# At most two pairs of weight slots in flight: a second wait before each weight transfer

### What is the reference?

```python
h   = rms_norm(x, norm_mix_pre)
z   = h @ w_in                      # columns split among four mixers
y_a = gmlp_mixer(...) @ a_w_out     # and y_b, y_c, y_d likewise
merged = sum(sigmoid(h @ w_gate[i] + b_gate[i]) * y_i)
x   = x + rms_norm(merged @ w_o, norm_mix_post)
gu  = rms_norm(x, norm_ffn_pre) @ w_ffn_in
f   = (silu(gu[..., :D_FF]) * gu[..., D_FF:]) @ w_ffn_out
x   = x + rms_norm(f, norm_ffn_post)
```

### What was edited?

A constant `IN_FLIGHT = 2` is added. From the third group on, SyncE waits for two things ahead of an issue: that the places in the ring are free, as before, and that the group two places ahead in the stream has landed, by that group's `landed` semaphore and the value that it reaches then.

```diff
 TAIL = (1, 1)
+IN_FLIGHT = 2
...
-            for s, n, _ in groups:
+            for g, (s, n, _) in enumerate(groups):
                 if s + n > RING:
 
                     sp.wait_ge(slot_done, s + n - RING)
+                if g >= IN_FLIGHT:
+
+                    first, _, value = groups[g - IN_FLIGHT]
+                    sp.wait_ge(landed[first % RING], value)
                 at = s % RING
                 rows_in = w[s * P:(s + n) * P, :].rearrange("(p q) m -> p q m", q=n)
                 if s < len(stream) - 1:
```

### What did one profiled run look like?

One profiled execution on the slowest core, in us unless ns is written; L12 is line 12 of the kernel. 1 busy time (PEld: TensorE's weight loads), 2 busy tenths in 40 slices (PEclk: granted clock), 3 DMA queues, 4 the chain that ended last, 5 costly groups with the idle time before them and its releaser, 6 DMA issues.

```text
span 791.7 us, 6107 instructions; the slowest of 8 cores (788.9 to 791.7 us)
## 1 busy us (share of the span) xinstructions
PE 601.8 (76%) x2633; PEld 235.2 (30%) x2633; DVE 128.2 (16%) x295; ACT 88.5 (11%) x158; POOL 3.2 (0%) x9
## 2 busy tenths in 40 slices
PE   2999998878878876686888776776677666766667
PEld 2454432222222221222233232432233232313235
DVE  3019430210040013004611001010000000000101
ACT  2001241110010010012121001010000000000111
POOL 1000000000000000000000000000000000000000
PEclk9999997777887899989779999899789999999988
DMA  8999999999999999999999999999999999999993
GB/s 241 344 342 346 344 342 345 344 339 343 344 347 340 348 341 346 346 341 344 348 345 338 342 346 345 346 344 349 344 345 344 345 335 344 341 339 347 345 337 124
DMA packets 20328, 265.61 MB, mean 336 GB/s; under 512 B 2415, under 2 KB 2863, under 8 KB 4173
## 3 DMA queue, kind: packets, MB, share of 16 engines
q1 hardware_dynamic: 19440, 263.73, 97.0%
q10 hardware_dynamic: 861, 1.49, 0.7%
HBM read 264.69 MB, written 0.52 MB: 335 GB/s over the span
## 4 chain that ended last, share of the span: by engine, by line
DMA 70%; PE 26%; DVE 2%; ACT 1%; issue 1%; SPq 0%; DVEq 0%; ACTq 0%
DMA ring<-weights 70%; PE psum L757 10%; PE psum L735 8%; PE psum L960 4%; PE psum L744 2%; ACT mixers L329 0%; PE psum L912 0%; DVE ht_region L656 0%; PE psum L751 0%; DVE x L660 0%; DVE stats L502 0%; PE psum L927 0%; DVE h_tok L631 0%; PE psum L792 0%; PE psum L985 0%
## 5 line engine op out<-in xcount | busy, mean ns | idle before, releaser
L757 PE MATMUL psum<-ring,cmap_region 128*64 128x512 f32 x704 | 180.5, 662 | 73.5 <-DMA ring<-weights 72.7
L757 PE MATMUL psum<-ring,ht_region 128*64 128x512 f32 x576 | 164.4, 687 | 39.2 <-DMA ring<-weights 39.1
L960 PE MATMUL psum<-ring,mixers 128*64 128x256 f32 x704 | 92.3, 423 | 34.3 <-DMA ring<-weights 23.8
L757 PEld LDWEIGHTS psum<-ring,cmap_region 128*64 128x64 f32 x704 | 56.1, 151 | 192.6 <-issue 128.6
L757 PEld LDWEIGHTS psum<-ring,ht_region 128*64 128x64 f32 x576 | 45.4, 152 | 145.1 <-issue 76.3
L329 ACT ACTIVATE mixers<-psum 64x512 f32<-64x512 f32 (+3 forms) x66 | 34.7, 529 | 405.7 <-PE psum L757 338.2
L960 PEld LDWEIGHTS psum<-ring,mixers 128*64 128x64 f32 x704 | 58.2, 153 | 65.5 <-ACT mixers L329 20.9
L735 PE MATMUL psum<-ring,ht_region 128*128 128x512 f32 (+1 forms) x160 | 64.3, 563 | 0.9 <-DMA ring<-weights 0.9
L624 DVE TENSOR_TENSOR g_sum<-psum,g_tmp 64x512 f32<-64x512 f32 x16 | 10.9, 683 | 215.7 <-ACT g_tmp L329 215.7
L688 DVE TENSOR_TENSOR mixers<-psum,mixers 64x512 f32<-64x512 f32 x11 | 7.5, 683 | 227.2 <-ACT mixers L329 227.2
L744 PE MATMUL psum<-ring,mixers 128*64 128x512 f32 x128 | 37.1, 740 | 8.2 <-ACT mixers L329 6.5
(11 more groups left out here) (118 smaller groups left out, 176.5 us busy)
## 6 DMA issues: line engine op xcount, KB each, us to landing
ring<-weights SPq DMA_DIRECT2D x124, 2048.0 KB, 38.2
x<-x_window SPq DMA_DIRECT2D x4, 256.0 KB, 6.0
cmap_region<-pool_map ACTq DMA_DIRECT2D x1, 1024.0 KB, 29.8
ring<-weights SPq DMA_DIRECT2D x1, 1024.0 KB, 35.8
ring<-weights SPq DMA_DIRECT2D x4, 256.0 KB, 35.0
out<-h_tok SPq DMA_DIRECT2D x2, 256.0 KB, 2.2
ws<-w_s_t ACTq DMA_DIRECT2D x1, 128.0 KB, 7.3
pool_m<-pool_matrix ACTq DMA_DIRECT2D x1, 128.0 KB, 13.7
```

The source lines that it names most:

```text
L757: last_mm = mm(psum[half, bank, :], lhs[:, k, OWN], slot[:, i * NW:i * NW + NW], start=k == 1 or (k == 0 and bias_row is None), stop=k >= ...
L960: last_mm = mm(psum[half, c, 0:HW], f_t[:, j % 2, i, :], slot[:, at:at + HW], start=j == 0 and i == 0, stop=j == FC - 1 and i == SLOT_KT - 1)
```

### How fast was the old version?

| | before |
|---|---|
| time, median of 3 runs (lowest to highest) | 794.71 us (792.68 to 796.8) |
| time of the profiled execution | 793.48 us |
| its span, slowest of 8 cores | 791.7 us (cores: 788.9 to 791.7) |
| TensorE matmul busy | 601.8 us, 76% |
| VectorE / ScalarE busy | 128.2 us / 88.5 us |
| DMA moved | 265.61 MB, mean 336 GB/s |

### What happened to the run time?

The kernel now needs 0.77% more time.

The kernel became slower: 803.13 us median of 9 executions (796.15 to 805.19) against 795.35 us (792.68 to 798.71), ratio 1.0077 with a 95% interval of 1.005 to 1.0103. The profiled execution took 796.15 us with a span of 794.3 us; it is the mildest of the nine, so its trace shows the loss in small.

What follows compares the result with a forecast made beforehand. The prediction took the weight stream to bound the kernel; 0 us for 126 groups and perhaps 1 or 2 us either way at ramp and tail gave 794.5 us, range 784 to 809 us.

Steps and rivals of the forecast that it cites:

- What bounds the kernel: Where the change acts, the weight stream (335 to 349 GB/s) sets the end; TensorE, which waits for weights, only follows.
- Places in the ring: SyncE's wait for free ring places: they come free early enough, with landed slots piling up in the ring as before.
- Whether two pairs keep the engines fed: DMA queue cut from about six pairs to two at most: no loss or gain from depth, 0 us for 126 groups.
- reserve of 3.6 us: Estimated time the DMA engines may run apart before one idles: up to 6.1 us of work, less issue and start.
- The strongest way to slower: Engines run apart beyond the reserve; 0.3 us bubble behind each of 125 issues, 833 us; slower overall had chance 0.29.
- Ramp and tail, 1 or 2 us either way: Start and end of the weight stream: perhaps 1 or 2 us gained or lost there.
- the sum: Whole kernel: 0 us for 126 groups, perhaps 1 or 2 us at ramp and tail either way, giving 794.5 us.

### Why was the prediction wrong?

**What bounds the kernel: right.** The prediction said that the weight stream sets the end and that TensorE only follows. After the change 96% of the chain that ended last is weight transfers.

**Places in the ring: right.** It said that places come free early enough. SyncE's time goes into the new wait, 687.2 us in 119 waits on the slowest core, and 0.2 us into the wait for a place.

**Whether two pairs keep the engines fed: wrong, and this step decided.** The prediction reckoned a reserve of 3.6 us by which the 16 DMA engines may run apart (6.1 us for the pair still in flight, less issue and start), and took it as enough, because the rate was 343 GB/s in a stretch with a shallow queue and 342 GB/s in one with a deep queue. But the shallow queue still held more than three pairs, and half of its pairs took 34.0 us or more to land, over five pairs' time, so the comparison said nothing of two. And how far the engines do run apart was in the trace of before and wasn't read: the 16 landings of one pair lie 6 to 11 us apart on average and 8.6 to 16.4 us near the end. The semaphore of a pair waits for the last of the 16, so with two pairs the engines that are ahead are held to the pace of the slowest. The spread fell to 2.6 to 3.0 us on average and 6.2 us at most, and where it passed the 3.6 us of the reserve, in 25 of 264 stretches of 20 us, the rate was 329.9 GB/s instead of 344.2. From 3 MB to 200 MB landed the stream took 584.3 us instead of 579.1 us, 0.9% more (measured on one chip, with the wait on all but the last twelve groups and with it on those alone).

**The main cause.** Two pairs in flight are too few: the wait keeps the DMA engines from running apart by more than about a pair, and in some stretches the weights come more slowly for it. With a third pair in flight and nothing else changed the time is that of before, ratio 0.9999 [0.9974, 1.0023]. The loss lies in the stream and not in its last transfers: with the second wait ahead of all but the last twelve of the 126 transfer groups the ratio is 1.008 [1.005, 1.011], ahead of the last twelve alone 1.0019 [0.9998, 1.004]. That the rate falls because the engines ahead are stopped, and not because the queue is short, is argued from the rate in the stretches with the widest spread and not shown by a run. The Trainium skill says in DMA: Bandwidth & Descriptors, section "Why a DMA increments its semaphore by 16 and not by 1", that the engines of one DMA finish independently and the semaphore counts them; the 16 separate landings in these traces agree, 6 to 11 us apart without the second wait.

**The strongest way to slower: right in its condition, wrong in its form and size.** It was that the engines run apart by more than the reserve, and that a bubble of 0.3 us behind each issue makes 833 us. The condition held in a tenth of the stretches. But the engines were idle for only some 1.5 us more per core; the other 4 us of the 5.6 us that the middle 250 MB took longer are packets that took longer, and the median time is 803.13 us. That this lies within the stated 784 to 809 us is no merit of the sum, which had 0 us for the stream.

**Ramp and tail, 1 or 2 us either way: mis-sized.** The tail gave back 5.5 us in the profiled execution: the last weights landed 3.9 us sooner behind the 255 MB mark, which fits engines that were held together and so finish together, and the core ended 1.6 us sooner behind them. So the mean core ended at 790.5 us there, against 790.4 us before, although the stream had lost 5.6 us.

**One core's sum for the slowest of eight: the step that was missing.** The prediction added up one core's stream. The loss isn't shared evenly: two neighbouring cores lose rate together (cores 4 and 5 at 327 and 326 GB/s from 60 to 160 us, while core 6 kept 344), in other executions other cores. So slowest and fastest core lie 14.2 us apart instead of 5.5, while the two cores of a neighbouring pair lie 2.9 us apart. The slowest core ended some 6 us later and the mean core some 2 us (an estimate: the means of nine executions, 799.8 and 792.1 us, against those of 44 executions of before, 795.1 and 791.9 us, less the 1.6 us by which these 44 ran longer than the nine behind the stated 795.35 us). The Trainium skill, HBM Reference, section "Specifications (TRN2)", says that the two cores of a pair share the bandwidth of their memory, about 358 GB/s for each; the low stretches that two neighbours have in common fit the sharing, which no run here tests, and from 60 to 160 us before the change each of the eight cores had 342 to 345 GB/s.

**What stays open** is why both cores of a pair have low stretches with two pairs in flight. Closeness of the engines alone isn't the reason: where a pair's landings lay within 2.5 us the rate was 344.4 GB/s, as before the change. That they meet in the same places because rows lie 16 KB apart was tried: with 4 KB of padding behind each row the wait still costs about 0.5% (1.0016 of before with the wait, 0.9969 without it, on two chips), so it isn't the whole of it. With padding behind each pair only, the loss is 1.0055 [1.0036, 1.0074] with no long low stretch in the trace. The low stretches are thus one form of the loss and not its condition. What would tell the lead from the length of the queue, a release of the next pair by the first of the 16 engines instead of the last, wasn't tried.

### What carries over to other kernels?

A wait for a whole transfer is a wait for the slowest of its 16 engines. Before a queue is cut short, read from the trace how far the landings of one transfer lie apart (here 6 to 11 us on average), and leave more than that behind the transfer that is waited for: here one pair behind it (6.1 us; two in flight) cost 0.8%, two pairs (12.2 us; three in flight) nothing. One case bears this out, and no more. On several cores, add up the slowest core: a change that leaves the mean core where it was can still move the time by what the cores come apart.

### What did the runs show of the hardware that was not expected?

- The 16 engines of one queue drift apart by themselves: the landings of one 2 MB pair lie 3.0 to 4.9 us apart in the first 100 us and 8.6 to 16.4 us behind 700 us, with all engines busy.
- An engine that shows no idle time isn't at its fastest: 16 KB packets took 608 ns at best and some 760 ns on average, and in a low stretch half of them stayed near the least (median 613 ns) while one in twenty took over 1445 ns.
- Engines held within 2.5 us of each other ran at the full 344.4 GB/s with two pairs in flight; the rate was lost where they came apart towards the limit, 329.9 GB/s with 3.6 us or more, and often in both cores of a pair of neighbours together.
- 4 KB of padding behind each 16 KB row made the kernel before faster by 0.31% (0.9969 [0.9952, 0.9987]). The Trainium skill, DMA: Bandwidth & Descriptors, section "Latency and other measured facts", reports that padding of 4 KB restores the rate at a row distance of 4 MiB; here padding shows, far smaller, at 16 KB.
